# Moving the products of a 31-tap causal convolution from GpSimd to ScalarE

## The chip, the cores and the metric

One core of a Trainium2 chip runs the kernel. The metric is the device time of one execution in microseconds. In this text PE is TensorE (matrix products), DVE is VectorE, ACT is ScalarE, POOL is GpSimd and SP is SyncE, which here only issues DMAs. SBUF is the on-chip memory, PSUM the accumulator memory of TensorE (eight banks, `bank[0]` to `bank[7]`).

## What is computed

Two decoder layers over 256 tokens with 1024 features. Each layer normalizes its input, multiplies it by one wide matrix, and gives the columns to four token mixers: A, dilated attention; B, a convolution module; C, an RWKV-7 state recurrence; D, gated linear attention. Their outputs go through one output projection. Then comes a SwiGLU, dense in layer 0, top 2 of 8 experts in layer 1. The change concerns mixer B:

```python
def _mixer_conv(zb, conv_w, conv_b, ln_g, ln_b):
    u, gate = _split(zb.astype(jnp.float32), SPLIT_B)
    h = u * jax.nn.sigmoid(gate)
    h = lax.conv_general_dilated(h, conv_w[:, None, :], padding=[(CONV_WIDTH - 1, 0)],
                                 feature_group_count=GROUP_W, ...) + conv_b
    h = _layer_norm(h.reshape(B, S, CONV_GROUPS, GROUP_W // CONV_GROUPS), CONV_LN_EPS)...
    return jax.nn.silu(h * ln_g + ln_b)
```

Each of 256 channels is filtered along the 256 tokens by its own 31 weights (CONV_WIDTH is 31), so the convolution is a sum of 31 shifted copies, each times a weight of the channel.

## The kernel before

All products with weights are made of three matrix products of split numbers. The weights come from memory in units of 128x1024 numbers (`raw`, `arena`), ACT writes the upper part of each number (`whi`, function `hi`, line 388), VectorE the rest (`wlo`, function `lo`, line 393), and TensorE multiplies (`three`, line 893). SP loads a unit when its slot has been split; a unit of the mixers overwrites a slot of `whi` and `wlo` once TensorE has used it. The input projection of a layer is 24 such units (z units), evacuated from PSUM by ACT (`z_evac`, line 547), and the output projection is 8.

There is no planner. Each engine has a program written by hand, in which work of all four mixers stands in a fixed order; semaphores connect the engines. An instruction that waits holds everything behind it on its engine.

Channels lie on partitions. Mixer B has two blocks of 128 channels (PAIRS = 2), so a tile of it is 128 x 2 x 256, 128x512 numbers. `uB` and `gB` are its two inputs, `hB` the padded product of u and the sigmoid of the gate (256 + 30 columns per block), `acc` (the memory of `uB`) the sum. GpSimd does the convolution alone, in `conv` (lines 1405 to 1419): when the gate's sigmoid (`B_sig`) and an operand of mixer C (`C_rh`) are ready it makes `hB` (line 1411), and then for each tap a product into `tap` (line 1415, a slice of `xnf`) and an addition into `acc` (line 1416). After each of these it waits for its own semaphore (`Chain`). The last addition raises `B_acc`, for which TensorE waits late in the layer, after the attention's last products, before it takes the mean of B (line 1216).

In the same time the other engines work on mixer C. It needs the inverses of eight triangular 128x128 matrices, made in six levels (LEVELS). In each level TensorE multiplies (line 1040), VectorE masks the result (line 1564, from PSUM), TensorE multiplies again (lines 1052 and 1063; in level 0 it transposes, lines 1038 and 1061), and ACT copies the new X and XT to SBUF (lines 642 and 644). Between the levels each engine has other things in its order: TensorE a z unit and pieces of mixer D (lines 1070, 1076, 1082), ACT the evacuation of that unit, one `whi` and pieces of D (lines 631, 633, 654 to 656, 663, 666) and A (648, 692, 695), VectorE some `wlo` and pieces of D (lines 1555 and 1556 before the levels; 1570, 1571 and 1573 between the masks of level 0 and of level 1; 1578 to 1580 behind). Ahead of the levels VectorE masks eight blocks from PSUM (line 1546) and adds the identity (line 1550). After level 5 come line 1108 (TensorE), copies of its result (ACT line 700, VectorE line 1614), the scan over four chunks (lines 1120 to 1166, VectorE 1619 and 1625), and the ends of D and C: VectorE 1633 and 1635 make D's output, 1470 splits it (`y_low`), ACT splits it with 561 (`y_high`). `gB` is used no more once `hB` is made.

Of the kernel before, what the change touches and what calls it, by code (L numbers as in the profile page):

```python
# [7 lines left out]
ALU = mybir.AluOpType  # L8
ACT = mybir.ActivationFunctionType
# [7 lines left out]
P = 128  # L17
D = 1024
S = 256
# [4 lines left out]
PAIRS = GROUP // P  # L24
HD = 64
CW = 31
# [7 lines left out]
LEVELS = 6  # L34
# [145 lines left out]
def build(nc, x, cons, vecs, lora, gla2, router, relb, wst, out):  # L180
    ctx = ExitStack()
    with ctx:
# [5 lines left out]
        def sem(name):  # L188
            if name not in sems:
                sems[name] = ctx.enter_context(nc.semaphore(name))  # L190
            return sems[name]
# [6 lines left out]
        xnf = sb("xnf", [P, KD, S])  # L198
# [20 lines left out]
        ext_dram = nc.dram_tensor("ext_dram", [P, 4, 3 * P], F32, kind="Internal").ap()  # L219
        xs = xsq[:, :].rearrange("p (t d) -> p t d", t=T)  # L220
        yT = xnf
        tap = xnf[:, 0:PAIRS, :]
        ssq, rstd, cnt = small[:, 0:2], small[:, 2:4], small[:, 4:5]
        negm, den, rden = small[:, 8:16], small[:, 16:24], small[:, 24:32]

# [4 lines left out]
        def V(L, name, i=0, n=1):  # L230
            return vec[:, L, VEC[name][0] + i:VEC[name][0] + i + n]
# [64 lines left out]
            return mats[:, n % 4, n // 4, :]  # L296

        acc, sqB = uB, hB[:, :, 0:S]


        am = Area(arena)
# [30 lines left out]
        def unit(L, u):  # L332
            return (0 if L == 0 else LAYER1_AT) + u
# [49 lines left out]
        def hi(e, n, reg=None):  # L383

            e.wait_ge(sem(f"raw_in{n % RING}"), at(reg, 16 * F_UNITS // RING, 16 * (n // RING + 1)))
            if n >= HELD:
                e.wait_ge(sem("w_used"), at(reg, F_UNITS, n - HELD + 1))
            e.activation(whi[:, n % HELD, used(n)], landing(n)[:, used(n)], ACT.Copy).then_inc(sem("w_high"), 1)  # L388
# [107 lines left out]
        def _(e):  # L496
            act = e.activation
# [36 lines left out]
            def z_evac(L, u):  # L534

                if u - 1 in V_UNITS:
                    return
                if u == V_UNITS[0]:
                    e.wait_ge(sem("D_vg"), L + 1)
                    act(vgD[:, 0, :], bank[u % 2][:, 0:VG], ACT.Copy).then_inc(sem("z_out"), 1)  # L540
                    e.wait_ge(sem("w_used"), unit(L, u) + 3)
                    act(vgD[:, 1, :], bank[(u + 1) % 2][:, 0:VG], ACT.Copy).then_inc(sem("z_out"), 2)
                    return
                dst, rows = z_at(u)
                e.wait_ge(sem("w_used"), unit(L, u) + (2 if rows else 1))
                src = bank[z_bank(u)]
                act(dst, src[:, :].rearrange("p (t c) -> p t c", t=T) if rows else src[:, 0:S], ACT.Copy)\
                    .then_inc(sem("z_out"), 2 if rows else 1)
# [19 lines left out]
                    act(ext[:, hh, :], bank[2 + hh][:, 0:3 * P], ACT.Copy).then_inc(sem("ext_sb"), 1)  # L568

            def mixers(L):  # L570
                if L > 0:
                    hi(e, unit(L, 0))
                norm(2 * L, units=([unit(L, u) for u in (0, 1, 2)[L:]], [unit(L, 3)]))
# [42 lines left out]
                for n, dst in enumerate((vtok, khtok, altok, betok)):  # L616
# [9 lines left out]
                e.wait_ge(sem("C_bv"), L + 1)  # L626
                act(BVs, bank[2][:, :].rearrange("p (t i m v) -> p t i m v", t=T, i=PAIRS, m=2), ACT.Copy)\
                    .then_inc(sem("C_bvs"), 1)

                e.wait_ge(sem("D_abs"), L + 1)  # L630
                act(els, els, ACT.Exp).then_inc(sem("D_e"), 1)
# [4 lines left out]
                def level(l):  # L636
                    k, n = LEVELS * L + l, (LEVELS - 2) * L + l - 1
                    for g in range(2):
                        part = slice(4 * g, 4 * g + 4)
                        if 0 < l < LEVELS - 1:  # L640
                            e.wait_ge(sem("C_px"), 2 * n + g + 1)
                            act(X[:, part, :], four(5 + g), ACT.Copy).then_inc(sem("C_xs"), 1)
                        e.wait_ge(sem("C_p"), 2 * k + g + 1)
                        act(XT[:, part, :], four((5 if l == 0 else 3) + g), ACT.Copy).then_inc(sem("C_x"), 1)
# [9 lines left out]
                act(eb, cumd, ACT.Exp, scale=1.0 / 16).then_inc(sem("D_exp"), 1)  # L654
                act(enb, cumd, ACT.Exp, scale=-1.0 / 16).then_inc(sem("D_exp"), 1)
                act(dl, dl, ACT.Exp, scale=1.0 / 16).then_inc(sem("D_exp"), 1)

                level(1)
                z_evac(L, 18)
                hi(e, unit(L, 22))  # L660
                e.wait_ge(sem("D_qd"), L + 1)
# [2 lines left out]
                ins.then_inc(sem("D_qx"), 1)  # L664
                e.wait_ge(sem("D_ktr"), L + 1)
                act(kltok, bank[2][:, 0:S].rearrange("p (t c) -> p t c", t=T), ACT.Copy).then_inc(sem("D_ktok"), 1)

                level(2)
                z_evac(L, 19)
                square_A(0)  # L670
                hi(e, unit(L, 23))

                level(3)
                z_evac(L, 20)
                hi(e, unit(L, 24))

                level(4)
                z_evac(L, 21)
                square_A(1)
                tables(SET_SILU)  # L680
# [4 lines left out]
                act(sqD, two(2), ACT.Square).then_inc(sem("D_sq"), 1)  # L685
                act(oD, two(2), ACT.Copy).then_inc(sem("D_oc"), 1)
                hi(e, unit(L, 26))

                level(5)
                for n in range(2):  # L690
# [8 lines left out]
                for q in range(2):  # L699
                    ins = act(WX[:, q, :, 0, :].rearrange("p t (m v) -> p t m v", m=2), w_part(0, q), ACT.Copy)  # L700
                ins.then_inc(sem("C_wx0"), 1)
                e.wait_ge(sem("D_ms"), L + 1)
                act(rsD, two(6), ACT.Ln, bias=C("eps", 0, 1)).then_inc(sem("D_lnm"), 1)
                hi(e, unit(L, 27))
                e.wait_ge(sem("D_lnm"), L + 1)
                act(rsD, rsD, ACT.Exp, scale=-0.5).then_inc(sem("D_rs"), 1)
                hi(e, unit(L, 28))
                y_high(L, 0, "y_D")
                hi(e, unit(L, 29))

                def softmax(t):
                    e.wait_ge(sem("A_max"), T * L + t + 1)
# [157 lines left out]
        def _(e):  # L870
# [93 lines left out]
            def mixers(L):  # L964
# [246 lines left out]
                        mm(o[:, P:S], vv[0], pt(4 + 2 * hh), start=False, stop=False, skip_group_check=True)  # L1211
                        ins = mm(o[:, P:S], vv[1], pt(5 + 2 * hh), start=False, stop=True, skip_group_check=True)
                ins.then_inc(sem("A_pv"), 1)
                e.wait_ge(sem("B_acc"), L + 1)
                e.wait_ge(sem("C_ln"), L + 1)
                mm(bank[2][:, :], blk, acc, start=True, stop=True).then_inc(sem("B_mean"), 1)
                e.wait_ge(sem("B_xc"), L + 1)
# [182 lines left out]

        @block.gpsimd
        def _(e):
            ch = Chain(e, sem("pool_chain"))

            def conv(L):

                e.wait_ge(sem("z_out"), Z_UNITS * L + UD0)
                e.memset(hB[:, :, 0:CW - 1], 0.0)
                e.wait_ge(sem("B_sig"), L + 1)
                e.wait_ge(sem("C_rh"), L + 1)  # L1410
                ch(e.tensor_tensor(hB[:, :, CW - 1:], uB, gB, ALU.mult))
                bias_ = V(L, "conv_b", 0, 2).unsqueeze(2).to_broadcast([P, PAIRS, S])
                for j in range(CW):
                    w = V(L, "conv_w", 2 * j, 2).unsqueeze(2).to_broadcast([P, PAIRS, S])
                    ch(e.tensor_tensor(tap, hB[:, :, j:j + S], w, ALU.mult))  # L1415
                    ins = e.tensor_tensor(acc, tap, acc if j > 0 else bias_, ALU.add)  # L1416
                    if j < CW - 1:
                        ch(ins)
                ins.then_inc(sem("B_acc"), 1)


            e.wait_ge(sem("ext_sb"), 4)
            e.dma_start(ext_dram, ext).then_inc(sem("ext_out"), 16)
            e.wait_ge(sem("ext_out"), 16)
            for t, dst in ((0, bias0), (1, bias1)):
                src = bass.AP(ext_dram.tensor, S - 1 - P * t, [[4 * 3 * P - 1, P], [3 * P, 4], [1, P * (t + 1)]])
                e.dma_start(dst[:], src).then_inc(sem("bias_in"), 16)
            e.wait_ge(sem("con_in"), 32)
            conv(0)
            conv(1)  # L1430
# [534 lines left out]
```

## Time and profile before

| quantity | value |
|---|---|
| time, median of 3 runs (range) | 1390.34 us (1389.49 to 1391.25) |
| profiled execution: time, span | 1391.95 us, 1390.1 us |
| TensorE busy | 1332.7 us, 96% of the span |
| VectorE busy | 1085.1 us, 78% |
| ScalarE busy | 927.2 us, 67%, 1275 instructions |
| GpSimd busy | 172.4 us, 12%, 135 instructions |
| HBM read | 348.62 MB |

Busy time is the time in which an engine had an instruction running; the shares are means over very different stages. A wait in brackets in a row is time in which the engine stood still before that instruction, with the last releaser behind the arrow. The durations of neighbouring instructions of one engine overlap a little, so the distance from start to start is the better price. The granted clock (PEclk) is the share of full speed that TensorE was given.

### The profile page before, as it was taken

How to read it: one execution, taken by the hardware profiler on the slowest of the kernel's cores; microseconds unless marked ns; L12 is line 12 of the kernel's file. 1: busy time of each engine (PE TensorE's matmuls, PEld its weight loads, DVE VectorE, ACT ScalarE, POOL GpSimd, SP SyncE). 2: the span in 40 equal slices, each digit the busy share in tenths (PEclk: the TensorE clock that was granted, in tenths of full speed). 3: DMA queues.
4: the chain of work that ended last, by engine and by line, in shares of the span. 5: the costliest groups of instructions: out<-in, count | busy, mean ns of one | idle time of the engine just before them, and what ended most of it. 6: DMA issues, size and time to landing. Idle time of an engine off the chain costs nothing.

```text
span 1390.1 us, 21538 instructions
## 1 busy us (share of the span) xinstructions
PE 1332.7 (96%) x7022; PEld 1110.8 (80%) x7022; DVE 1085.1 (78%) x1279; ACT 927.2 (67%) x1275; POOL 172.4 (12%) x135
## 2 busy tenths in 40 slices
PE   6999989999989999899999999999999999999997
PEld 6989668888789886788778788788788787887885
DVE  4795665555467857888998998998998988988996
ACT  6545464444356454678778778777777877878784
POOL 0199400000002992000000000000000000000000
PEclk9999999999999999899999999999999999999999
DMA  8412155555342122499999899899899899998994
GB/s 306 147 53 92 61 176 188 184 187 189 106 169 76 61 76 100 162 362 330 335 359 334 335 358 347 331 358 346 331 351 358 319 353 348 334 355 323 357 376 175
DMA packets 97086, 351.34 MB, mean 253 GB/s; under 512 B 10928, under 2 KB 11712, under 8 KB 96896
## 3 DMA queue, kind: packets, MB, share of 16 engines
q1 hardware_dynamic: 96368, 348.75, 69.5%
q0 software_dynamic: 368, 1.57, 0.3%
q8 instruction: 40, 0.66, 0.2%
q10 hardware_dynamic: 288, 0.18, 0.0%
q14 instruction: 22, 0.18, 0.0%
HBM read 348.62 MB, written 1.84 MB: 252 GB/s over the span
## 4 chain that ended last, share of the span: by engine, by line
PE 88%; DVE 7%; issue 1%; ACT 1%; DMA 1%; SPq 0%; DVEq 0%; ACTq 0%
PE bank L893 75%; PE bank L1308 2%; DVE wlo L393 2%; PE bank L1246 2%; PE bank L1063 1%; PE bank L1052 1%; PE bank L1040 1%; PE bank L1319 1%; DVE arena L1546 1%; DMA raw<-in_wst 1%; DMA arena<-in_wst 1%; ACT whi L388 0%; PE bank L976 0%; DVE arena L1550 0%; DVE htlo L1705 0%
## 5 line engine op out<-in xcount | busy, mean ns | idle before, releaser
L393 DVE TENSOR_TENSOR wlo<-raw,whi 128x1024 fp32r<-128x1024 f32 x460 | 562.9, 1245 | 77.5 <-ACT whi L388 73.4
L388 ACT ACTIVATE whi<-raw 128x1024 fp32r<-128x1024 f32 x460 | 482.6, 1056 | 114.3 <-PE bank L893 67.7
L893 PE MATMUL bank<-whi,xhi 128*128 128x512 f32 (+2 forms) x1008 | 401.9, 399 | 4.4 <-DVE xlo L1448 2.5
L893 PE MATMUL bank<-whi,xlo 128*128 128x512 f32 (+2 forms) x1008 | 389.3, 386 | 0.0
L893 PE MATMUL bank<-wlo,xhi 128*128 128x512 f32 (+2 forms) x1008 | 387.3, 384 | 0.0
L393 DVE TENSOR_TENSOR wlo<-arena,whi 128x1024 fp32r<-128x1024 f32 x198 | 241.3, 1222 | 72.2 <-ACT whi L388 69.6
L388 ACT ACTIVATE whi<-arena 128x1024 fp32r<-128x1024 f32 x198 | 209.4, 1062 | 64.0 <-PE bank L893 53.3
L893 PEld LDWEIGHTS bank<-whi,xhi 128*128 128x128 f32 x1008 | 190.2, 189 | 41.3 <-issue 7.1
L893 PEld LDWEIGHTS bank<-whi,xlo 128*128 128x128 f32 x1008 | 190.0, 189 | 39.1
L893 PEld LDWEIGHTS bank<-wlo,xhi 128*128 128x128 f32 x1008 | 190.6, 189 | 36.2 <-issue 1.9
L893 PE MATMUL bank<-whi,hthi 128*128 128x512 f32 x440 | 174.8, 397 | 9.8 <-DVE htlo L1705 9.8
L893 PE MATMUL bank<-whi,htlo 128*128 128x512 f32 x440 | 174.1, 396 | 0.0
L893 PE MATMUL bank<-wlo,hthi 128*128 128x512 f32 x440 | 173.7, 395 | 0.0
L893 PEld LDWEIGHTS bank<-whi,hthi 128*128 128x128 f32 x440 | 82.6, 188 | 32.0 <-issue 9.3
L893 PEld LDWEIGHTS bank<-whi,htlo 128*128 128x128 f32 x440 | 82.6, 188 | 19.8
L893 PEld LDWEIGHTS bank<-wlo,hthi 128*128 128x128 f32 x440 | 82.6, 188 | 19.4
L893 PE MATMUL bank<-xhi,whi 128*128 128x256 f32 x304 | 89.4, 294 | 1.8 <-DVE xlo L1448 1.4
L1416 POOL TENSOR_TENSOR arena<-xnf,arena 128x512 f32<-128x512 f32 x60 | 87.7, 1461 | 4.7
L755 ACT ACTIVATE hthi<-bank 128x256 fp32r<-128x256 f32 x110 | 40.9, 382 | 70.0 <-PE bank L1246 69.7
L893 PE MATMUL bank<-xlo,whi 128*128 128x256 f32 x304 | 86.8, 285 | 0.0
L893 PE MATMUL bank<-xhi,wlo 128*128 128x256 f32 x304 | 86.7, 285 | 0.0
L1415 POOL TENSOR_TENSOR xnf<-arena,vec 128x512 f32<-128x512 f32 x62 | 76.0, 1226 | 4.9
(273 smaller groups left out, 1254.7 us busy)
## 6 DMA issues: line engine op xcount, KB each, us to landing
raw<-in_wst SPq DMA_DIRECT2D x458, 512.0 KB, 5.2
arena<-in_wst SPq DMA_DIRECT2D x198, 512.0 KB, 5.1
con<-in_cons SPq DMA_DIRECT2D x1, 1414.0 KB, 11.0
h<-in_x SPq DMA_DIRECT2D x2, 512.0 KB, 4.5
out_h<-h SPq DMA_DIRECT2D x4, 256.0 KB, 3.3
lor<-in_lora SPq DMA_DIRECT2D x1, 768.0 KB, 12.4
ext_dram<-arena POOLq DMA_DIRECT2D x1, 768.0 KB, 7.8
bias<-ext_dram POOLq DMA_DIRECT2D x1, 512.0 KB, 6.4
```

The lines of the kernel that those rows point to most:

```text
L388: e.activation(whi[:, n % HELD, used(n)], landing(n)[:, used(n)], ACT.Copy).then_inc(sem("w_high"), 1)
L393: e.tensor_tensor(wlo[:, n % HELD, used(n)], landing(n)[:, used(n)], whi[:, n % HELD, used(n)].bitcast(F32), ALU.subtract).then_inc(sem("w ...
L755: act(hthi[:, buf, :], bank[b][:, 0:2 * P], ACT.Copy).then_inc(sem("hthi"), 1)
L893: ins = mm(out_, a, b, start=start and n == 0, stop=stop_ and n == 2, skip_group_check=True)
L1040: ins = mm(o, mats[:, n, 0, :], X[:, n, :], start=True, stop=True)
L1052: ins = mm(bank[5 + g][:, (n % 4) * P:(n % 4 + 1) * P], XT[:, n, :], mats[:, n, 2, :], start=True, stop=True)
L1063: ins = mm(o, mats[:, n, 2, :], XT[:, n, :], start=True, stop=True)
L1246: ins = e.transpose(bank[b][:, i * P:(i + 1) * P], hm[:, buf, i * P:(i + 1) * P], ident)
L1308: ins = mm(bank[5 + k2][:, k * P:(k + 1) * P], xs[:, t, kk * P:(kk + 1) * P], sel[:, t, :], start=t == 0, stop=t == 1, skip_group_check=True)
L1319: ins = mm(bank[COMBINE[n]][:, :], selt[:, t, :], y_part(part, half), start=i == 0, stop=i == 1)
L1415: ch(e.tensor_tensor(tap, hB[:, :, j:j + S], w, ALU.mult))
L1416: ins = e.tensor_tensor(acc, tap, acc if j > 0 else bias_, ALU.add)
```

## The change

The product of a tap is made by ACT, with two activations of the function Copy with the channel's weight as the scale (one for each block of 128 channels), into one of two buffers: the old `tap`, and the memory of `gB`. GpSimd only adds, and waits for each tap (`B_tap`) and for its own last addition (`B_add`). ACT waits, ahead of tap j, for the addition of tap j - 2 or, for the first two, for the making of `hB`. GpSimd begins to add after both masks of level 0 (`C_m1s`). The 31 taps stand in ACT's program in 13 groups (`weigh(n)`): 2 behind the copy BVs, 2 behind the Exps of D in level 0, then 3 directly behind each of the levels 1, 2 and 3 and 2 at the end of their other work, 2 behind level 4, 4 ahead of level 5, 2 behind the first copy of WX, 2 ahead of `y_high` of mixer D and 2 behind it. TensorE waits for the last addition instead of `B_acc`.

```diff
-        tap = xnf[:, 0:PAIRS, :]
+        taps = (xnf[:, 0:PAIRS, :], gB)
...
             def mixers(L):
+                done = [0]
+
+                def weigh(n):
+                    for j in range(done[0], done[0] + n):
+                        e.wait_ge(sem("B_add"), (CW + 1) * L + max(j, 1))
+                        for i in range(PAIRS):
+                            ins = act(taps[j % 2][:, i, :], hB[:, i, j:j + S], ACT.Copy, scale=V(L, "conv_w", 2 * j + i))
+                        ins.then_inc(sem("B_tap"), 1)
+                    done[0] += n
...
                 act(BVs, bank[2][:, :].rearrange("p (t i m v) -> p t i m v", t=T, i=PAIRS, m=2), ACT.Copy)\
                     .then_inc(sem("C_bvs"), 1)
+                weigh(2)
...
                 act(dl, dl, ACT.Exp, scale=1.0 / 16).then_inc(sem("D_exp"), 1)
+                weigh(2)
 
                 level(1)
+                weigh(3)
                 z_evac(L, 18)
                 hi(e, unit(L, 22))
...
+                weigh(2)
 
                 level(2)
+                weigh(3)
                 z_evac(L, 19)
                 square_A(0)
                 hi(e, unit(L, 23))
+                weigh(2)
 
                 level(3)
+                weigh(3)
                 z_evac(L, 20)
                 hi(e, unit(L, 24))
+                weigh(2)
 
                 level(4)
+                weigh(2)
                 z_evac(L, 21)
...
                 hi(e, unit(L, 26))
+                weigh(4)
 
                 level(5)
...
                 ins.then_inc(sem("C_wx0"), 1)
+                weigh(2)
                 e.wait_ge(sem("D_ms"), L + 1)
...
                 hi(e, unit(L, 28))
+                weigh(2)
                 y_high(L, 0, "y_D")
+                weigh(2)
                 hi(e, unit(L, 29))
...
-                e.wait_ge(sem("B_acc"), L + 1)
+                e.wait_ge(sem("B_add"), (CW + 1) * (L + 1))
...
-            ch = Chain(e, sem("pool_chain"))
...
-                ch(e.tensor_tensor(hB[:, :, CW - 1:], uB, gB, ALU.mult))
+                e.tensor_tensor(hB[:, :, CW - 1:], uB, gB, ALU.mult).then_inc(sem("B_add"), 1)
                 bias_ = V(L, "conv_b", 0, 2).unsqueeze(2).to_broadcast([P, PAIRS, S])
+                e.wait_ge(sem("C_m1s"), 2 * LEVELS * L + 2)
                 for j in range(CW):
-                    w = V(L, "conv_w", 2 * j, 2).unsqueeze(2).to_broadcast([P, PAIRS, S])
-                    ch(e.tensor_tensor(tap, hB[:, :, j:j + S], w, ALU.mult))
-                    ins = e.tensor_tensor(acc, tap, acc if j > 0 else bias_, ALU.add)
-                    if j < CW - 1:
-                        ch(ins)
-                ins.then_inc(sem("B_acc"), 1)
+                    e.wait_ge(sem("B_tap"), CW * L + j + 1)
+                    e.wait_ge(sem("B_add"), (CW + 1) * L + j + 1)
+                    e.tensor_tensor(acc, taps[j % 2], acc if j > 0 else bias_, ALU.add).then_inc(sem("B_add"), 1)
```

## Rows read from the trace of the kernel before

**Rows 1.** Stretches: busy us of PE, PEld, DVE, ACT, POOL; granted clock, DMA share, GB/s.
```profile
35.00:150.00 115.00, 110.99 (x904) 100.97 (x903) 83.36 (x101) 61.87 (x105) 80.71 (x62) 1.00 0.26 87
...
420.00:556.00 136.00, 129.33 (x957) 111.98 (x956) 95.71 (x123) 73.16 (x131) 85.09 (x64) 0.99 0.23 76
...
620.00:1390.00 770.00, 753.62 (x3465) 614.95 (x3464) 679.84 (x751) 595.25 (x755) 0.00 (x0) 1.00 0.91 337
```

**Rows 2.** TensorE's timeline, layer 0; then who waited for L1564, both layers.
```profile
79.80 0.39 PE L893 MATMUL bank<-xhi,whi 128*128 128x256 f32 x1 [0.20 <-DVE wlo L393]
...
83.82 1.26 PE L1061 MATMUL bank<-con,arena 128*128 128x128 f32 x8 [0.88 <-DVE arena L1564]
...
89.14 1.16 PE L1052 MATMUL bank<-arena 128*128 128x128 f32 x8 [2.27 <-DVE arena L1564]
...
  PE bank L1052: 4.6, 2
...
  PE bank L1061: 1.8, 2
```

**Rows 3.** VectorE's timeline, layer 0: start us, us, instruction.
```profile
75.04 2.49 DVE L1550 TENSOR_TENSOR arena<-arena,con 128x512 f32<-128x512 f32 x2
77.46 4.26 DVE L393 TENSOR_TENSOR wlo<-raw,whi 128x1024 fp32r<-128x1024 f32 x2
...
83.09 1.28 DVE L1564 TENSOR_TENSOR arena<-bank,con 128x512 f32<-128x512 f32 x2
...
87.18 1.30 DVE L1573 TENSOR_TENSOR arena<-arena 128x256 f32<-128x256 f32 x1
```

**Rows 4.** L393 from 160 to 420 us (ns, shortest/median/longest); VectorE's timeline without GpSimd.
```profile
L393 DVE TENSOR_TENSOR wlo<-raw,whi x63: 1214/1225/1227, 164.7 to 415.4; 128x1024 fp32r<-128x1024 f32 x63
...
161.28 0.69 DVE L1680 TENSOR_TENSOR xnf<-arena 128x512 f32<-128x512 f32 x1
```

**Rows 5.** A stretch of layer 1 (granted clock third from the end).
```profile
463.00:469.00 6.00, 5.37 (x33) 5.37 (x34) 5.97 (x6) 2.82 (x6) 5.69 (x5) 0.72 0.00 0
```

**Rows 6.** ACT's timeline in levels 1 and 2, layer 0; one stretch by engine.
```profile
97.12 1.69 ACT L663 ACTIVATE arena<-arena,con 128x256 f32<-128x256 f32 x4
...
104.50 0.38 ACT L547 ACTIVATE xsq<-bank 128x256 f32<-128x256 f32 x1 [2.27 <-PE bank L893]
...
78.00:149.00 71.00, 67.14 (x560) 60.52 (x560) 50.06 (x53) 36.68 (x62) 67.16 (x50) 1.00 0.20 68
```

**Rows 7.** The chain of waits, layer 0, levels 2 to 4.
```profile
96.07 1.79 PE bank L1040 x16
...
106.18 1.78 PE bank L1040 x16
...
115.62 1.98 PE bank L1040 x16
```

**Rows 8.** GpSimd's timeline, layer 0; then its additions as a group (busy us, mean ns).
```profile
66.40 1.94 POOL L1411 TENSOR_TENSOR arena<-arena,xsq 128x512 f32<-128x512 f32 x1 [14.63 <-DVE arena L1537]
...
94.60 2.15 POOL L1416 TENSOR_TENSOR arena<-xnf,arena 128x512 f32<-128x512 f32 x1
...
97.94 1.28 POOL L1416 TENSOR_TENSOR arena<-xnf,arena 128x512 f32<-128x512 f32 x1
99.30 1.10 POOL L1415 TENSOR_TENSOR xnf<-arena,vec 128x512 f32<-128x512 f32 x1
...
L1416 POOL TENSOR_TENSOR arena<-xnf,arena 128x512 f32<-128x512 f32 x30 | 44.3, 1477 | 2.4
```

**Rows 9.** Timelines behind level 4, layer 0: TensorE, VectorE.
```profile
137.92 1.95 PE L1108 MATMUL bank<-arena 128*128 128x128 f32 x16
...
139.90 0.76 DVE L1614 COPY arena<-bank 128x256 f32<-128x256 f32 x2 [0.83 <-PE bank L1108]
...
146.84 1.65 DVE L1635 TENSOR_TENSOR xnf<-arena 128x512 f32<-128x512 f32 x1
149.52 1.76 DVE L1470 TENSOR_TENSOR xlo<-xnf,xhi 128x512 fp32r<-128x512 f32 x1
```

More of the change, by code:

```diff
@@ L707, in mixers @@
                 hi(e, unit(L, 28))
+                weigh(2)
                 y_high(L, 0, "y_D")
+                weigh(2)
                 hi(e, unit(L, 29))
+                assert done[0] == CW
                 def softmax(t):
```

## The prediction

> **What bounds the kernel now.** I read the stretches first [rows 1]. From 620 us on the experts run: TensorE is busy 754 of 770 us, and GpSimd, the only engine that loses work by this change, does nothing. The convolution lives in two stretches, one in each layer: 35 to 150 us and 420 to 556 us, with 81 and 85 us of GpSimd in them. Only they can change; all behind them starts earlier or later by what they win or lose.
>
> In these stretches TensorE works nearly without a gap, so I looked for what its gaps wait for. Between 79 and 90 us it stands still three times: 0.20 us before the products of z unit 17 (for VectorE's wlo), 0.88 us before the transposes of L1061 (for the masks of L1564), 2.27 us before L1052 (again L1564) [rows 2]. The sum is 3.35 us. Over both layers L1052 waits 4.6 us and L1061 1.8 us for L1564, so layer 1 has the same gaps again [rows 2]. They wait for VectorE, which has no idle time from 75 to 89 us, and whose queue there is strangely slow [rows 3]: the two additions of L1550 take 2.49 us, the two wlo 4.26, L1555 and L1556 together 1.4 (81.7 to 83.1), and L1570 to L1573 4.1 us (84.4 to 88.5), nearly all of it with both inputs in SBUF while GpSimd is busy. The undisturbed prices stand further on, after GpSimd has ended: 1.225 us for one wlo (63 of them), 0.69 for a 128x512 product [rows 4]. L1564, which reads PSUM, keeps its 0.64 us each (1.27 for two) beside GpSimd [rows 3]. So it is two SBUF operands beside GpSimd that cost about double.
>
> **What is removed.** 62 products per kernel on GpSimd go, and all 62 adds move behind the first masks of level 0 (L1564). GpSimd works now from 66.4 us on to the end of the stretch [rows 1, 8]; it will multiply once (1.94 us), rest until about 81 us, and then add.
> VectorE's queue from 75.1 us on: L1550 1.3 instead of 2.4 (two of 0.69, which overlap a little), to 76.4; two wlo 2.35 instead of 4.2, to 78.75; L1555 0.41 and L1556 0.5 to 79.65; the two masks 1.27 to 80.9 instead of 84.36. Its forerunner on TensorE, L1038, ends at 79.6, in time. That is 3.45 us on VectorE, more than TensorE can use: products of unit 17 start at 79.6 and run 2.9 us to 82.6, L1061 follows at once (1.1 us, to 83.7), L1040 to 85.5. L1040's first half wants the queue free for its mask by 84.7: L1570 starts when ACT has done Exp and Ln, 81.0, beside adds 0 and 1, and even at the slow price of 4.1 us ends at 85.1. That leaves at most 0.4 us of gap; uncovered parts (the two adds end at 83.4) bring it near zero. I take the whole 3.35 us in each layer, bounded by these gaps from above and by 0.4 us less from below, with the masks' lead of 1.7 us over L1061 as cover.
>
> **The clock.** In layer 1 the gaps are followed by TensorE at a granted clock of 0.72 over 463 to 469 us, that is 3.4 us at 1.2 instead of 2.4 GHz [rows 5]; layer 0 has the same gaps and no fall behind them. Without gaps it should not fall there: 0.28 x 6 = 1.7 us. Layer 0 has the same fall at 152 to 158 us, again 1.7 us, behind short small products; it can stay, vanish or appear in layer 1 too. I take -1.7 in all, bounds 0 and -3.4.
>
> **What is added, and what hides it.** On ACT 62 copies with a scale per layer, two for a tap. The nearest row is L663, the same shape and a scale per partition: four in 1.69 us, 0.40 us from start to start [rows 6]. So 0.80 us for a tap and 24.8 us for a layer. ACT is busy 36.7 of the 71 us from 78 to 149 [rows 6], so 34 us are free; it becomes 61.5 of 71. Whether it is hidden is read level by level. In level 2 ACT copies X and XT from about 99 to 102.2, waits 2.27 us for unit 19 (104.50), and TensorE wants the copies back only at L1040, 106.18 [rows 6, 7], since 2.9 us of z products and 1.7 of attention stand between. Five taps are put into a level, 4.0 us, against 2.3 + 2.6 us of ACT's waits.
> Each tap also waits for the add two before it. One add takes 1.28 us, the next starts 1.36 after it [rows 8], so three taps in a row take 0.8 + 0.8 + 1.45, not 2.4: about 3.05 us; four 4.3. Walked in the old times: weigh(2) ahead of level 2 ends at 101.95, so the four copies run 101.95 to 104.0 back to back (0.5 us each, not at TensorE's pace of 0.9) against the need at 106.18: 2.2 us to spare. Weigh(3), unit 19, the square, a whi (1.05) and weigh(2) end at 110.45; level 3's copies end at 112.45 against 115.6: 3.1 to spare. Level 4's are on time. At level 1, right behind the shortened stretch, they end 1.7 us ahead of L1040. Weigh(4) behind level 4 ends at 135.85; level 5's two copies, no longer at TensorE's pace, end at 136.9, where L1108 starts at 137.92 [rows 9]: 1.0 us to spare. The roots and L1610 behind them come 2 us late, but L1610 then meets a resting GpSimd, and the copy of L1614 starts at 140.05 instead of 139.90. I cost the copies at 0.1 us a layer; with the cover gone they would cost up to 5 x 0.8 us a level.
> The waits queue ACT's later work: unit copies (2 us late, wanted 4 us or more later), whi (the slots read in time, loads start earlier), then SP's loads follow VectorE's wlo, which are not later. GpSimd's queue holds nothing else after its first bias DMAs. TensorE's wait for the last add: it ends near 151.5, wanted after 172.
>
> **The last stretch,** 145 to 152 us, is VectorE's: L1633, L1635 (1.65) and the xlo of L1470 (1.76), against 0.69 free [rows 9, 4]. Adds 27 to 30 are still there, so only some of it clears: L1633 comes free (-0.75), L1635 and L1470 each meet an add. Bounds 0 and -2.8 in layer 0, +1.0 and -1.4 in layer 1, where L1470 ran free by luck. I take -0.9 and -0.3, near the lower half, since two of the three meet an add.
> By the Trainium skill, SBUF (State Buffer), section "Who interferes with whom", a VectorE instruction with two SBUF inputs and a GpSimd instruction that reads SBUF exclude each other, and whoever issued first keeps the port to its end. It speaks against this part of the change: the adds, the longer of the two operations, stay, and with an add ahead of each operation the last stretch would give nothing, 8.2 us in all and 1382.1.
>
> **The sum.** 3.35 + 3.35 + 1.7 + 0.9 + 0.3 - 0.2 = 9.4 us. The profiled execution has 1391.95 us (span 1390.1), so 1382.5; that execution is 1.6 us over the median of the runs, 1390.34, from which I get 1380.9.
>
> **The rivals.**
> A. ACT's slip reaches TensorE in part. For it: adds of 2.15 us exist, when VectorE has a wlo beside them (94.60 [rows 8]), and the mean add was 1.48 us [rows 8]; one or two slow adds in a weigh use up the 1.0 us at L1108 and delay ACT's roots for VectorE. 1 us at two places in two layers, 4 us back: gain 5.4, 1384.9. Against it: GpSimd rests between weighs.
> B. No measurable change (within 0.2%, 2.8 us, about what a measurement of this kernel can tell): the first gaps do not close, since the weigh behind BVs and that behind the Exps delay VectorE's L1570 and the level 1 copies. If 1.5 us of each layer's 3.4 stays, the clock falls again and A holds as well, 9.4 - 3 - 1.7 - 4 = 0.7: 1389.6.
> C. Slower: two buffers chain ACT to GpSimd, in ACT's own queue ahead of the level copies. With every add at 2.2 us, five take 11.0 us, where level 2 lasts 10.1 (96.1 to 106.2) and level 3 9.4. That is 1.2 us for each of three levels, 2 us at the four taps and 2 in the last weighs: 7.6 a layer, 15.2 less 9.4 won, +5.8: 1396.1. It decides from a mean add of about 1.94 us (4.7 of the 7.6 us, between 1.48 and 2.2). For it: 2.1 to 2.3 us adds are in the trace, about one in six. Against: VectorE fills its queue only partly in the levels. The lock of the skill's SBUF page is what would let a train of VectorE work hold back the adds.
> D. More than the sum: layer 0's fall of the clock goes too and the last stretch clears, 9.4 + 1.7 + 2 = 13.1: 1377.2.
>
> **How the numbers follow.** The forecast 0.58 (its own range 1378.5 to 1383.5), A 0.19, B 0.08, C 0.07, D 0.08. Faster is the forecast, A and D, 0.85; same B, 0.08; slower C, 0.07. The range leaves out C, B and a part of D: 1377.5 to 1386.5.
>
> **What would show it.** GpSimd busy about 90 us instead of 172, its rows 1.3 us adds only, with rests; L1550 near 1.3 us and the wlo at 77 us near 2.3 for two; L893 of unit 17, L1061 and L1052 without a wait for L1564; the granted clock 1.00 behind it in layer 1. ACT busy about 977 us, its copies of level 2 back to back. The forecast is wrong if L1040 or L1108 wait for ACT's copies, if L1614 starts over 0.5 us later behind L1108, or if most adds take over 1.9 us.

## The result, and the profile of the changed kernel

The changed kernel takes 1376.03 us (median of 4 runs, 1374.51 to 1376.94) against 1390.8 us: a ratio of 0.9893 (95% interval 0.988 to 0.9905), 14.8 us less. Later runs of both, among them a second profile of each, gave 1376.35 us as the median of all 8 runs of the changed kernel (two of them at 1380.0 and 1380.6) and 1390.9 of 8 more of the one before. The profiled execution has 1376.78 us, its span 1375.0, against 1390.1 before. So the sign and most of the mechanism were as forecast (1380.9), the size was not: 14.8 us instead of 9.4, and 1376.03 us lies outside the range of 1377.5 to 1386.5 us.

The profile of the changed kernel, whole execution: busy us, share, instructions of each engine.

```profile
PE 1326.5 (96%) x7022; PEld 1107.3 (81%) x7022; DVE 1059.5 (77%) x1279; ACT 972.2 (71%) x1399; POOL 91.9 (7%) x73
```

TensorE and VectorE run the same number of instructions as before, ACT 124 more, GpSimd 62 fewer. VectorE's same 1279 instructions take 25.6 us less. With one tap in place of 31 (experiment 4) they take 14.6 us less still, 1044.9 us, so what GpSimd's work cost them was some 40 us, and the change removes over half of it.

VectorE's timeline in layer 0 after the change, which answers [rows 3] (line numbers are 20 higher):

```profile
75.19 1.28 DVE L1570 TENSOR_TENSOR arena<-arena,con 128x512 f32<-128x512 f32 x2
76.39 2.35 DVE L393 TENSOR_TENSOR wlo<-raw,whi 128x1024 fp32r<-128x1024 f32 x2
...
79.61 1.28 DVE L1584 TENSOR_TENSOR arena<-bank,con 128x512 f32<-128x512 f32 x2
81.11 1.19 DVE L1590 SCALAR_TENSOR_TENSOR arena<-arena 128x256 f32<-128x256 f32 x1 [0.21 <-ACT arena L644]
82.33 1.65 DVE L1591 TENSOR_TENSOR_SCAN arena<-con,arena 128x256 f32<-128x256 f32 x1
84.02 0.43 DVE L1593 TENSOR_TENSOR arena<-arena 128x256 f32<-128x256 f32 x1
84.42 0.69 DVE L1584 TENSOR_TENSOR arena<-bank,con 128x512 f32<-128x512 f32 x1
```

The additions and the two wlo have their undisturbed price again, and the first masks end at 80.9 us. L1590 and the scan behind it still meet the first two adds and take 1.19 and 1.65 us, where they take 0.42 and 0.69 in the kernel with one tap (experiment 4); L1593, past them, is fast. The masks that read PSUM cost the same with and without GpSimd: 1.28 us for two.

TensorE's timeline of the same time, which answers [rows 2]:

```profile
78.64 1.09 PE L1062 MATMUL bank<-con,arena 128*128 128x128 f32 x8
79.49 0.36 PE L917 MATMUL bank<-xhi,whi 128*128 128x256 f32 x1
...
82.45 1.03 PE L1085 MATMUL bank<-con,arena 128*128 128x128 f32 x8
83.32 1.95 PE L1064 MATMUL bank<-arena 128*128 128x128 f32 x16
85.16 1.16 PE L1076 MATMUL bank<-arena 128*128 128x128 f32 x8
```

None of them waits. L1076 starts at 85.16, where its twin L1052 started at 89.14, though this execution began the stretch 0.2 us later.

**Where the time went.** The first start of some instructions, read from the timelines, cuts both executions into stretches (us):

| stretch | before | after | after, 2nd profile |
|---|---|---|---|
| to the transposes of C, layer 0 | 67.1 | 67.3 | 67.9 |
| to L1052 (after: L1076), level 1 | 22.0 | 17.9 | 17.8 |
| to the scan, L1120 (L1144) | 51.7 | 51.7 | 51.8 |
| to the copy of C's output, L1644 (L1664) | 11.8 | 10.0 | 9.9 |
| to C's variance, L1196 (L1220) | 4.5 | 3.3 | 3.4 |
| to B's variance, L1218 (L1242) | 19.1 | 19.0 | 19.0 |
| to the first transpose of the dense part | 38.3 | 37.0 | 37.0 |
| dense part, to its last transposes | 164.4 | 164.5 | 164.5 |
| to the transposes of C, layer 1 | 62.7 | 61.6 | 64.7 |
| to L1052, level 1 | 22.0 | 17.9 | 17.8 |
| to the scan | 53.3 | 51.7 | 51.8 |
| to the copy of C's output | 10.3 | 10.0 | 9.9 |
| the rest | 862.9 | 863.1 | 862.7 |

Where both columns show the full clock, the gain is 4.1 + 4.1 in the first stretches and 1.8 + 0.3 in the last ones: 10.3 us. The other 5.2 us, 1.2 + 1.3 + 1.1 + 1.6, stand in stretches with a fall of the granted clock. Against them stand 0.2 at the head and 0.2 in the rest, which gives the 15.1 us between the spans.

Of the kernel before, three falls stand at 153, 194 and 389 us, the fourth is that of [rows 5]; a fifth, from 566 us on, has a twin after the change, and both lie in the rest (busy us of PE, PEld, DVE, ACT, POOL; granted clock third from the end):

```profile
152.00:158.00 6.00, 5.86 (x25) 2.87 (x25) 3.68 (x8) 1.84 (x8) 3.76 (x4) 0.72 0.02 4
194.00:202.00 8.00, 6.84 (x18) 5.40 (x19) 6.82 (x12) 4.63 (x9) 0.00 (x0) 0.57 0.28 80
389.00:393.00 4.00, 3.55 (x16) 3.28 (x16) 2.60 (x6) 2.66 (x6) 0.00 (x0) 0.57 0.60 192
```

After the change, the first two stretches of time at full clock, then the twin of the fall at 194 us:

```profile
463.00:469.00 6.00, 6.00 (x42) 4.95 (x41) 0.69 (x1) 5.39 (x14) 4.95 (x5) 1.00 0.26 87
152.00:158.00 6.00, 6.00 (x33) 4.91 (x32) 5.83 (x11) 4.37 (x13) 0.00 (x0) 1.00 0.00 0
184.00:192.00 8.00, 5.95 (x21) 4.61 (x19) 5.39 (x11) 6.60 (x12) 0.00 (x0) 0.57 0.00 0
```

The falls at 153, 389 and 464 us have no twin in this profile of the changed kernel. The one at 194 us has, and lasts as long (0.57 over 8 us in both). It begins nearly 3 us earlier in the work, so that more of it lies on TensorE's waits: TensorE is busy 5.95 of the 8 us instead of 6.84.

The mean granted clock of whole executions sizes the clock's part without a profile. Of 17 runs of the kernel before, the two with a mean of 0.993 took 1386.1 and 1386.2 us; of the changed kernel's eight, the four with 0.993 took 1375.3 to 1376.8. At an equal clock the change wins about 10 us. The means over all these runs are 0.9893 before and 0.9925 after, and the other 4 to 5 us go with that.

### The profile page after: what moved, and what is told of

The parts are those of the page before. It is cut to its first block, busy times and chain, and to the rows that moved or that the text cites. A ratio compares the mean times of both kernels' runs of the same rounds, so it can differ in the third digit from the quotient of the medians.

```text
span 1375.0 us, 21662 instructions
## 1 busy us (share of the span) xinstructions
PE 1326.5 (96%) x7022; PEld 1107.3 (81%) x7022; DVE 1059.5 (77%) x1279; ACT 972.2 (71%) x1399; POOL 91.9 (7%) x73
## 3 DMA queue, kind: packets, MB, share of 16 engines
HBM read 348.62 MB, written 1.84 MB: 255 GB/s over the span
## 4 chain that ended last, share of the span: by engine, by line
PE 89%; DVE 4%; ACT 3%; DMA 1%; issue 1%; POOL 0%; SPq 0%; DVEq 0%; ACTq 0%; POOLq 0%
PE bank L917 76%; PE bank L1332 2%; PE bank L1270 2%; PE bank L1076 1%; PE bank L1064 1%; PE bank L1087 1%; DMA raw<-in_wst 1%; DVE wlo L393 1%; PE bank L1343 1%; ACT whi L388 1%; PE bank L1031 1%; DMA arena<-in_wst 0%; ACT L502 0%; POOL arena L1440 0%; PE bank L1000 0%
## 5 line engine op out<-in xcount | busy, mean ns | idle before, releaser
L393 DVE TENSOR_TENSOR wlo<-raw,whi 128x1024 fp32r<-128x1024 f32 x460 | 556.5, 1231 | 76.7 <-ACT whi L388 72.3
L393 DVE TENSOR_TENSOR wlo<-arena,whi 128x1024 fp32r<-128x1024 f32 x198 | 241.3, 1222 | 71.5 <-ACT whi L388 68.5
L1725 DVE TENSOR_TENSOR htlo<-bank,hthi 128x256 fp32r<-128x256 f32 x110 | 45.2, 419 | 32.1 <-ACT hthi L779 32.1
L774 ACT ACTIVATE arena<-bank 128x256 f32<-128x256 f32 x110 | 42.1, 382 | 35.9 <-PE bank L917 35.1
```

What stands on the lines that cost most here:

```text
L393: e.tensor_tensor(wlo[:, n % HELD, used(n)], landing(n)[:, used(n)], whi[:, n % HELD, used(n)].bitcast(F32), ALU.subtract).then_inc(sem("w ...
L774: act(sg[:, buf, :], bank[b][:, 0:2 * P], ACT.Silu).then_inc(sem("silu"), 1)
L1725: tt(htlo[:, buf, :], bank[b][:, 0:2 * P], hthi[:, buf, :].bitcast(F32), ALU.subtract)\
```

## The experiments

Each edit is against the kernel that its expectation names; each ratio is to runs of the kernel before on the same chip, whose medians are 1390.8 to 1391.4 us.

**1. The late start alone.** The kernel before, with GpSimd's first tap behind the masks.

```diff
                 ch(e.tensor_tensor(hB[:, :, CW - 1:], uB, gB, ALU.mult))
+                e.wait_ge(sem("C_m1s"), 2 * LEVELS * L + 2)
```

> The kernel before with one wait added: GpSimd does products and adds as before, but begins with the first tap only behind the first masks of level 0. Theory (VectorE's operations with two SBUF inputs are held by GpSimd's work, and in the first stretch TensorE waits for VectorE): the gaps before unit 17, L1061 and L1052 close as in the kernel after, about 3.6 us a layer, and with them the fall of the clock in layer 1 (1.7 us). But GpSimd then works from 81 to about 167 us, beside all of the last stretch and of the softmax, so VectorE's products there become slow (four or five of 0.7 us more each): 3 us lost a layer. 1385 to 1388 us. Rival (the late start alone is what wins, moving the products is worth nothing): 1376 to 1378 us.

Measured: 1400.74 us, ratio 1.0071 (1.0051 to 1.0092), slower. From the transposes to level 1 it has 17.9 and 17.8 us, exactly as the changed kernel: the wait alone closes the gaps, even with the full load of products behind it. The loss is behind. From C's variance to B's mean it takes 24.4 us in layer 0 and 24.5 in layer 1, where the kernels before and after take 16.3 and 16.2. The end of the softmax there, VectorE:

```profile
154.31 1.58 DVE L1678 TENSOR_TENSOR arena<-arena 128x512 f32<-128x512 f32 x1
155.92 1.66 DVE L1680 TENSOR_TENSOR arena<-arena 128x512 f32<-128x512 f32 x1
157.62 1.42 DVE L1681 TENSOR_TENSOR xnf<-arena 128x512 f32<-128x512 f32 x1
...
162.61 1.76 DVE L1471 TENSOR_TENSOR xlo<-xnf,xhi 128x512 fp32r<-128x512 f32 x1
164.29 8.49 DVE L393 TENSOR_TENSOR wlo<-raw,whi 128x1024 fp32r<-128x1024 f32 x4
```

and GpSimd's last two operations of the layer, then a stretch by engine:

```profile
167.56 1.91 POOL L1416 TENSOR_TENSOR xnf<-arena,vec 128x512 f32<-128x512 f32 x1
169.55 2.14 POOL L1417 TENSOR_TENSOR arena<-xnf,arena 128x512 f32<-128x512 f32 x1
...
161.00:171.00 10.00, 7.27 (x23) 5.53 (x22) 10.00 (x6) 2.86 (x4) 9.61 (x6) 0.50 0.28 97
```

The L1680 of [rows 4], 0.69 us alone, is L1681 here and takes 1.42; L1680, the product ahead of it, takes 1.66; four wlo take 8.49 us where one alone takes 1.22. In layer 0 TensorE's products behind these operations (L893) begin 6.0 us later, counted from C's variance, and as its clock is at half for all ten microseconds, the products of this unit take 7.87 us instead of 5.68. GpSimd ends at 171.7 us and the mean of B starts at 176.0 without a wait for its sum, so what costs is the load beside VectorE, not a late sum. I had put this at 3 us a layer; it is 8.1 and 8.3. Moving the work is worth 4 us a layer, and with the full load behind it costs twice that: halving the load is what makes the move possible.

**2. The masks' wait removed.** The changed kernel, adds as soon as taps are there.

```diff
-                e.wait_ge(sem("C_m1s"), 2 * LEVELS * L + 2)
```

> The kernel after without the wait for the first masks: the adds of taps 0 and 1 start when ACT has made the taps, at about 79.5 us instead of 81. Theory: only two adds move, they meet L1575 and L1576 of VectorE, and the masks have 1.7 us to spare: 1375.5 to 1377 us, no gap before L1085 over 0.3 us. Rival (the place of the first add decides): the gaps come back in part, 1379 to 1382 us.

Measured: 1376.37 us (ratio 0.9896, 0.9863 to 0.9929), the changed kernel's time. Its profile, that of the slowest of the four runs (1381.56 us), has 17.9 us from the transposes to level 1 in both layers. GpSimd's first add in it:

```profile
80.20 1.04 POOL L1439 TENSOR_TENSOR arena<-xnf,vec 128x512 f32<-128x512 f32 x1 [11.11 <-ACT xnf L577]
```

It waits for ACT's tap now and starts 12.3 us behind the transposes, 13.7 in the changed kernel. That is late enough: once ACT makes the taps, the wait for the masks gains nothing measurable.

**3. The gaps put back, without GpSimd.** The changed kernel, with repeats of two VectorE operations.

```diff
-                ch(ts(cumd, bank[6][:, 0:S], V(L, "gb"), None, ALU.add))
+                for _ in range(8):
+                    ch(ts(cumd, bank[6][:, 0:S], V(L, "gb"), None, ALU.add))
...
-                        ch(stt(lsg, cumd, 0.0, els, ALU.min, ALU.subtract))
+                        for _ in range(6):
+                            ch(stt(lsg, cumd, 0.0, els, ALU.min, ALU.subtract))
```

> The kernel after with repeats of two operations of VectorE whose results are the same each time: L1575 eight times instead of one (about 3.3 us) ahead of the masks of level 0, and L1590 six times ahead of those of level 1 (about 2.4 us). GpSimd's work stays as in the kernel after. Theory: the gaps of TensorE come back at the old places, 3.5 to 4 us a layer, so 7 to 8 us in all, and with them a fall of the granted clock in or behind one of the stretches, 1 to 2 us more: 1383.5 to 1386 us. Rival (the clock falls at random, gaps have no part in it): 7 us and no fall at the gaps, and the falls elsewhere as in the kernel after. A second rival (the gaps were not what TensorE lost): under 4 us in all.

Measured: 1391.83 us (ratio 1.0012, 0.9993 to 1.0032), all of the gain gone. Who waited for the masks of L1585 in it (us, times), and two stretches behind the gaps:

```profile
  PE bank L1076: 7.3, 2
...
  PE bank L1085: 2.8, 2
...
90.00:97.00 7.00, 6.09 (x31) 6.10 (x32) 4.76 (x7) 4.39 (x10) 3.59 (x2) 0.55 0.16 56
462.00:469.00 7.00, 6.60 (x33) 6.61 (x34) 4.25 (x6) 4.19 (x10) 3.59 (x2) 0.55 0.22 73
```

The gaps came out longer than in the kernel before, 10.1 us over both layers instead of 6.4 [rows 2], and the stretch to level 1 is 23.4 us, 5.5 over the changed kernel's. Behind them the clock is 0.55 in both layers, and the stretch to the scan takes 54.3 and 54.6 us instead of 51.7. I had put the loss at 3.5 to 4 us a layer, but the eight repeats take 4.1 us and the six 4.4, in which one meets an add (1.39 us instead of 0.43). So a late VectorE, with GpSimd's and ACT's work as in the changed kernel, makes the loss, and 2.6 to 2.9 us for each layer come on top from the clock. With the profiles of experiment 6 the falls can be counted: behind the gaps of the first stretches one stands in four of six cases in the kernel before and in two of two here, and in none of the 18 first stretches of the nine profiles without gaps. The rival that gaps have no part in it fails.

**4. What the remaining adds and the copies cost.** First the kernel before with one tap, then the changed kernel without products.

```diff
-                for j in range(CW):
+                for j in range(1):
...
-                    if j < CW - 1:
+                    if j < 0:
```

> The kernel before with one tap of the convolution instead of 31 on GpSimd, and none on ACT: the output is that of a one-tap convolution. It bounds what GpSimd's work costs the other engines. Theory (the products on ACT cost the path nothing; the adds left on GpSimd cost only in the last stretch): the first stretches as in the kernel after (-3.9 us each from the transposes to L1076), the last stretch 1 us shorter than there in each layer since L1655's forerunner runs free: 1373 to 1376 us. Rival (ACT's 62 copies a layer delay level copies or the roots and eat a part): over 4 us below the kernel after, under 1372, with the stretch from L1076 to the scan shorter than its 51.7 us.

```diff
-                    for j in range(done[0], done[0] + n):
-                        e.wait_ge(sem("B_add"), (CW + 1) * L + max(j, 1))
-                        for i in range(PAIRS):
-                            ins = act(taps[j % 2][:, i, :], hB[:, i, j:j + S], ACT.Copy, scale=V(L, "conv_w", 2 * j + i))
-                        ins.then_inc(sem("B_tap"), 1)
...
-                    e.wait_ge(sem("B_tap"), CW * L + j + 1)
...
-                    e.tensor_tensor(acc, taps[j % 2], acc if j > 0 else bias_, ALU.add).then_inc(sem("B_add"), 1)
+                    e.tensor_tensor(acc, hB[:, :, j:j + S], acc if j > 0 else bias_, ALU.add).then_inc(sem("B_add"), 1)
```

> The kernel after without the products: GpSimd adds the shifted copies unweighted, with the same late start, and ACT does nothing for them; nothing paces the adds, so they run from 81 to about 126 us. Theory: the same first stretch within 0.4 us (the first adds meet L1590 to L1600), the same 51.7 us from L1076 to the scan, the last stretch free of adds and 1 us shorter: 1373.5 to 1376.5 us. Rival (handing over between ACT and GpSimd costs the path): 2 us or more off the stretch from L1076 to the scan.

Measured: 1376.03 us (0.9897, 0.9878 to 0.9916) with one tap, 1376.6 us (0.9898, 0.9878 to 0.9917) without products. Both leave out most or all of the weights' products, so their output is not that of the convolution. Neither is measurably below the changed kernel. With one tap the stretch to the scan is 51.6 us in both layers and the last one 9.8 and 9.9; the changed kernel has 51.7 and 10.0. So ACT's 62 copies a layer are hidden to 0.1 us, and the adds that are left cost 0.1 to 0.2 us in the last stretch. What the convolution still costs the other mixers is about 0.3 us a layer. I had expected a last stretch 1 us shorter in both; experiment 5 shows why it is not.

ACT in level 2 of the changed kernel shows how near to its limit this is:

```profile
96.30 0.90 ACT L577 ACTIVATE xsq<-arena,vec 128x256 f32<-128x256 f32 x2
97.10 0.90 ACT L577 ACTIVATE xnf<-arena,vec 128x256 f32<-128x256 f32 x2
97.90 0.58 ACT L653 ACTIVATE arena<-bank 128x512 f32<-128x512 f32 x1
...
99.33 0.59 ACT L655 ACTIVATE arena<-bank 128x512 f32<-128x512 f32 x1
...
102.10 0.91 ACT L577 ACTIVATE xsq<-arena,vec 128x256 f32<-128x256 f32 x2 [0.58 <-POOL arena L1440]
```

Two products take 0.80 us from start to start. The four level copies run back to back, done at 99.9 for the L1064 of level 3 at 102.2, and the third tap waits 0.58 us for an add.

**5. The last adds moved behind `y_high`.** The changed kernel.

```diff
-                weigh(2)
                 y_high(L, 0, "y_D")
-                weigh(2)
+                weigh(4)
```

> The kernel after with the two taps that ACT makes ahead of y_high of D put behind it, four in a row. The adds then start when L1655 is done, and run beside operations of VectorE that read PSUM or have one input in SBUF. Theory: L1655 takes 0.7 instead of 1.65 us, the scan's end comes 0.9 us earlier in each layer: 1374 to 1375.5 us, ratio to the kernel after 0.9986. Rival (the add is met by another operation instead, xlo of L1490): no gain, 1376 to 1377 us.

Measured: 1378.33 us (median of 5; ratio to the kernel before 0.9903, 0.9886 to 0.992), not faster; its profile has a fall of the clock ahead of layer 1 that experiment 6 comes to. L1654, the L1655 of the changed kernel, which takes 1.65 us there, does run free now, and behind it VectorE waits for TensorE (VectorE's timeline, layer 0):

```profile
142.94 0.69 DVE L1654 TENSOR_TENSOR xnf<-arena 128x512 f32<-128x512 f32 x1
...
146.10 0.61 DVE L1638 SCALAR_TENSOR_TENSOR arena<-bank,arena,con 128x128 f32<-128x128 f32 x2 [0.74 <-PE bank L1173]
147.46 0.69 DVE L1663 COPY arena<-bank 128x512 f32<-128x512 f32 x1 [0.75 <-PE bank L1189]
```

The stretch from the scan to the copy is 9.9 us, 10.0 before. The microsecond that VectorE won became a wait for TensorE's states: the last stretch is TensorE's once the slow operations are gone.

**6. Second profiles, and an attempt to choose the clock's pattern.** Both kernels unchanged; then three unused square roots ahead of ACT's first one (six in the second of these kernels), in the changed kernel and, three, in the kernel before.

> The kernel after, unchanged, for a second profile: 1375 to 1377 us. If the clock's falls belong to the order of the work, they stand at the same places (one at about 185 us, none at 152, at 389 and behind the first stretch of layer 1). If they are chance, other places show them, and the times of the stretches between differ by about 1 us.

> The kernel before, unchanged, for a second profile: 1388 to 1392 us. If the clock falls behind TensorE's gaps wherever these are, a fall stands again behind the first stretch of a layer (89 or 463 us); in which of the two is open. If places are chance, none stands there.

```diff
+                    for _ in range(3 if n == 0 and t == 0 else 0):
+                        act(small[:, 40 + _:41 + _], ssq[:, t:t + 1], ACT.Sqrt, scale=1.0 / D, bias=C("eps", 0, 1))
```

> The kernel after with three extra square roots of ACT (results unused) ahead of its first one, at 12 us: all that follows starts about 0.7 us later, nothing else changes. The two profiles of the kernel after differ by 3.2 us; the one with the transposes of C at 67.3 us has a fall of the clock of 6.8 us at 185 and none at 381, the ones with 67.9 us one of 3.4 at 190 and one of 10.2 at 381. Theory (what counts is when the gaps come, to half a microsecond): the transposes at about 67.9 to 68.6 us, the second pattern, 1378.5 to 1381 us in most runs. Rival (each execution draws its falls by itself): both patterns as without the delay, median 1377 us.

> The same with six extra square roots, about 1.4 us later. Theory: the falls stand at times that follow the delay in steps, so again a pattern of its own, between 1376 and 1382 us, the same in most runs; I do not know which. Rival: both patterns mixed, median 1377.5 us.

> The kernel before with the same delay of about 0.7 us. Both of its profiles have the falls at 153, 194, 389, 463 us. Theory: the falls behind the gaps at 89 and 463 us depend on the start too; a fall may come behind the gap of layer 0 or vanish behind that of layer 1, and the time moves by up to 3.5 us: 1388 to 1395 us, the rest of the stretches (22.0 us from the transposes to L1052, 51.7 to the scan at full clock) unchanged. Rival: 1391.5 us and the same falls.

Measured: the changed kernel again 1377.96 us (0.9905, 0.9868 to 0.9942), the one before again 1390.89 us (1.0, 0.999 to 1.0011); with the roots 1376.5 us, 1375.74 us, and the kernel before 1390.99 us. The roots moved nothing by a set amount: the transposes of C stand at 67.7 and 67.1 us, within what executions of one kernel show (67.3 and 67.9). They did not serve as a delay, and whether 0.7 us of delay chooses a pattern stays untried.

The profiles still tell something. The second profile of the changed kernel has a stretch at half the clock that the first does not have in the same time:

```profile
380.00:391.00 11.00, 8.81 (x41) 8.44 (x42) 8.91 (x17) 6.57 (x14) 0.00 (x0) 0.53 0.37 116
```

The first has a clock of 1.00 there and does 72 products instead of 41. That is the norm ahead of layer 1, where TensorE has gaps in every kernel, and it is 3.1 of the 3.2 us between the two spans. The four profiles of the changed kernel and its close kin with the transposes at 67.7 us or earlier (the first of the changed kernel, both with roots, the one without products) have the full clock there; the three at 67.9 or 68.0 us (the second of the changed kernel, experiments 2 and 5) have the fall. Of the kernel before, two profiles have falls at 153 and 464 us, and the third, which starts the transposes 0.4 us later, has none at 153, but one behind the gap of layer 0 and one behind that of layer 1:

```profile
89.00:95.00 6.00, 5.47 (x34) 5.47 (x35) 5.96 (x6) 2.73 (x6) 5.61 (x6) 0.72 0.01 3
152.00:158.00 6.00, 5.41 (x31) 3.24 (x31) 4.61 (x11) 2.00 (x8) 4.33 (x4) 1.00 0.01 3
462.00:468.00 6.00, 6.00 (x41) 6.00 (x41) 5.96 (x5) 2.48 (x5) 5.68 (x5) 0.74 0.00 0
```

The third profile of the kernel before shows a second thing that differs between executions, at the full clock: its layer 0 takes 10.3 us from the scan to the copy of C's output, where the other two take 11.8.

So a gap makes a fall possible, and whether it comes differs between executions with some tenths of a microsecond of their time. What draws the one or the other I have seen only as this coincidence.

## Why the prediction missed, point by point

**What bounded the kernel: right.** TensorE waited for VectorE, which GpSimd held. All three gaps are gone [rows 2], the operations ahead of the masks have their undisturbed price [rows 3, 4], and experiment 3 takes the gain back by making VectorE late.

**The first stretch: right in kind, under-sized.** I summed the idle times of the three rows, 3.35 us a layer; the stretch became 4.1 us shorter. An idle row counts from the modelled end of the last matmul to the start of the next, and leaves out a part of what a stop costs. TensorE's starts before, beside those of [rows 2]:

```profile
78.51 1.09 PE L1038 MATMUL bank<-con,arena 128*128 128x128 f32 x8
...
84.92 1.95 PE L1040 MATMUL bank<-arena 128*128 128x128 f32 x16
```

From L1038 to unit 17 it is 1.29 us, 0.85 after the change; from unit 17 to L1061 4.02 and 2.96; from L1061 to L1040 1.10 and 0.87; from L1040 to L1052 4.22 and 1.84. That is 4.1 us together, where the idle rows give 3.35. The distance between the starts on both sides of the gaps, held against the same instructions in a level without gaps, would have been the term. Missed: 1.5 us in two layers.

**The clock: the step that failed.** Forecast 1.7 us, for the one fall that I tied to a gap [rows 5]. In the first pair of profiles it is 5.2 us: that fall 1.6, the one at 153 us 1.2, and 1.3 and 1.1 in the norms around the dense part, which the forecast put at nothing, since the change does not touch them. One of these two falls went, the other came earlier in the work. I could not have read from one trace that earlier work moves them. It is not one lucky pair either: at an equal mean clock the two kernels differ by about 10 us, and the other 4 to 5 us of the 14.8 go with the higher mean clock of the changed kernel. In its second profile the same term is smaller by 3.1 us ahead of layer 1. Both answers belong to the result: the changed kernel's eight runs lie between 1374.5 and 1380.6 us, and 17 of the kernel before between 1386.1 and 1394.4. What decides which fall comes where stays open. The trace of before showed four falls between 150 and 470 us; I bounded two of them (0 to -3.4 us) and let the range end 3.4 us below the forecast for all terms together, which was too narrow.

**The last stretch: 2.1 us instead of 1.2, in part by luck.** I let both L1635 and L1470 meet an add; of their twins L1655 met one, L1490 none. VectorE's rows after the change, GpSimd's add, and the twin of L1470 in the third profile of the kernel before:

```profile
142.21 1.65 DVE L1655 TENSOR_TENSOR xnf<-arena 128x512 f32<-128x512 f32 x1
144.90 0.68 DVE L1490 TENSOR_TENSOR xlo<-xnf,xhi 128x512 fp32r<-128x512 f32 x1
142.00 1.31 POOL L1440 TENSOR_TENSOR arena<-xsq,arena 128x512 f32<-128x512 f32 x1 [1.88 <-ACT xsq L577]
151.17 0.68 DVE L1472 TENSOR_TENSOR xlo<-xnf,xhi 128x512 fp32r<-128x512 f32 x1
```

In that third profile the split of D's output ran free in layer 0 before the change too, and the stretch took 10.3 us. Against it the change wins 0.3 us in this stretch and not 1.8, so what it is worth here is 0.3 to 1.8 us in layer 0, by what GpSimd's operations meet. The forecast of 0.9 for layer 0 lies inside that, and the 0.3 for layer 1 is what came.

The rule of the Trainium skill, SBUF — State Buffer, section "Who interferes with whom", by which I reckoned this term at zero as the other case, is borne out in kind and not in that sum: L1655 starts 0.2 us after the add that began at 142.00 us and ends 0.55 us after that add's end at 143.31. But most operations met no add, since GpSimd rests between taps. Experiment 5 adds what I had not asked: what is late next. It is TensorE, within 0.1 us, so no more was to be had here than 2 us in layer 0.

**ACT's load: right.** 0.80 us a tap, level copies at 99.9 against a need at 102.2, the roots 2.2 us later against L1132 than against its twin L1108 before, and the copy L1634 at 2.10 us behind the start of L1132 where it was 1.98; hidden to 0.1 us a layer (experiment 4), where I had charged 0.1. In one place the cover was thinner than I wrote: from 120 to 136 us the chain of waits runs through ACT and two adds of GpSimd, and TensorE's L1144 waits 0.18 us for VectorE's L1634.

**The rivals.** D (13.1 us, chance 0.08) is nearest in time, and half of it happened: layer 0's fall went. Its other half did only in part, since L1655 met an add in both layers, and the rest of the 14.8 us came from terms that D lacks, the first stretches and the falls in the norms. So D's number is close in part by luck. A and B did not occur. C's condition did not arise: adds of 2.1 us are there, three in layer 0, and cost ACT stalls of up to 1.3 us that nobody waits for.

The terms together: 8.2 (first stretches) + 2.1 (last) + 5.2 (clock) - 0.4 (head and the rest) = 15.1 us, against 6.7 + 1.2 + 1.7 - 0.2 = 9.4.

## What to carry to other kernels

Before moving work to an idle engine, look at what its neighbour's two-operand instructions cost while it runs: here GpSimd's products and additions made VectorE's queue nearly twice as slow at the one place where TensorE waited for it. Where a change closes gaps of TensorE, price the distance between starts, not the idle rows, and look at the granted clock in all stretches with gaps, also behind the change. A kernel whose falls differ between executions needs a range as wide as they are, and a second profile before a term of 1 us is believed; comparing executions with the same mean clock takes the falls out of the difference. A late start without less work only moves the collision: it won 4 us and lost 8 in each layer.

## What was not expected of the hardware

Executions of one and the same kernel differ by 3 us through a single stretch at half the clock (380 to 391 us, granted clock 0.53 against 1.00), 230 us behind the last tap of layer 0, while the stretches at full clock up to there agree within 0.1 us in the changed kernel. In the kernel before one does not: 11.8, 11.8 and 10.3 us in three profiles, by what GpSimd's operations met. And a gap of TensorE of some 3 us in three pieces costs, beside its own length, 0.8 us at its edges, and 1.6 us or nothing by the clock behind it (before: 1.6 in layer 1 three times of three, in layer 0 once of three); the 5 us gaps of experiment 3 had 2.6 to 2.9 us from the clock.
